# A one-core layer (S5 scan, retention, 32 experts): small matmuls of the trunk laid beside dense ones, GpSimd's work between taps and scan given to other engines, the gate tables placed behind the first rows

**Profile.** The page is one execution under the profiler, slowest core; times in us unless marked ns, Lnnn a source line. Parts: engine busy times, 40 slices in busy tenths (PEclk is TensorE's granted clock), DMA queues, the critical chain, the costliest instruction groups (busy, mean ns, idle before and its releaser), DMA issues.

```text
span 1751.8 us, 23707 instructions
## 1 busy us (share of the span) xinstructions
PE 1675.0 (96%) x8158; PEld 1401.1 (80%) x8158; DVE 1294.4 (74%) x1028; ACT 1028.5 (59%) x831; POOL 447.2 (26%) x411
## 2 busy tenths in 40 slices
PE   6999999999993899999999999999999999999995
PEld 5899878888891688888888888888888888888883
DVE  5532632044526898999899999999899989998995
ACT  4212222052213577777777777777777777777773
POOL 4818996000003012211121112111211121111211
PEclk9979999599996899999999999999999999999997
DMA  5212122023254699999999999999999999999982
GB/s 198 74 47 96 52 72 97 0 88 144 97 203 182 257 363 377 362 376 368 365 377 371 372 371 356 380 372 370 366 369 370 362 373 368 378 372 366 371 322 102
DMA packets 75364, 477.66 MB, mean 273 GB/s; under 512 B 12832, under 2 KB 12960, under 8 KB 21120
## 3 DMA queue, kind: packets, MB, share of 16 engines
q1 hardware_dynamic: 62208, 448.11, 67.0%
q0 software_dynamic: 9808, 17.99, 4.3%
q10 hardware_dynamic: 3312, 11.06, 1.7%
HBM read 470.15 MB, written 23.07 MB: 282 GB/s over the span
## 4 chain that ended last, share of the span: by engine, by line
PE 93%; DVE 2%; DMA 2%; ACT 1%; issue 1%; ACTq 0%; POOL 0%; POOLq 0%; SPq 0%; DVEq 0%
PE bank L1523 20%; PE bank L1524 20%; PE bank L1527 20%; PE bank L1300 15%; PE bank L1317 5%; PE bank L1515 2%; PE bank L1505 2%; PE bank L1511 2%; PE bank L1361 1%; PE bank L1424 1%; PE bank L1422 1%; PE bank L1393 1%; PE bank L1426 1%; PE bank L1382 0%; DMA big<-h_rows,get 0%
## 5 line engine op out<-in xcount | busy, mean ns | idle before, releaser
L1086 DVE TENSOR_TENSOR w_lo<-ring,w_hi 128x2048 fp32r<-128x2048 f32 x384 | 873.0, 2287 | 66.2 <-ACT w_hi L797 57.1
L797 ACT ACTIVATE w_hi<-ring 128x2048 fp32r<-128x2048 f32 x384 | 737.4, 1920 | 258.7 <-PE bank L1527 258.5
L1523 PE MATMUL bank<-w_hi,x_hi 128*128 128x512 f32 x1032 | 403.9, 391 | 0.7 <-DVE x_lo L1201 0.7
L1524 PE MATMUL bank<-w_hi,x_lo 128*128 128x512 f32 x1032 | 403.6, 391 | 0.0
L1527 PE MATMUL bank<-w_lo,x_hi 128*128 128x512 f32 x1032 | 277.0, 390 | 0.0
L1524 PEld LDWEIGHTS bank<-w_hi,x_lo 128*128 128x128 f32 x1032 | 194.5, 188 | 41.6
L1527 PEld LDWEIGHTS bank<-w_lo,x_hi 128*128 128x128 f32 x1032 | 194.4, 188 | 41.1
L1523 PEld LDWEIGHTS bank<-w_hi,x_hi 128*128 128x128 f32 x1032 | 194.7, 189 | 40.0 <-DVE x_lo L1201 1.1
L633 POOL DMA_INDIRECT sums<-big,put x32 | 50.9, 1592 | 667.6 <-ACT big L851 667.6
L1523 PE MATMUL bank<-w_hi,a_hi 128*128 128x512 f32 x512 | 202.1, 395 | 0.0
L1524 PE MATMUL bank<-w_hi,a_lo 128*128 128x512 f32 x512 | 199.4, 389 | 0.0
(11 more groups left out here) (303 smaller groups left out, 2186.0 us busy)
## 6 DMA issues: line engine op xcount, KB each, us to landing
ring<-we SPq DMA_DIRECT2D x389, 1024.0 KB, 7.3
ring<-wt SPq DMA_DIRECT2D x33, 1024.0 KB, 4.8
big<-x ACTq DMA_DIRECT2D x8, 512.0 KB, 6.9
h_rows<-big ACTq DMA_DIRECT2D x4, 512.0 KB, 5.9
sums<-big ACTq DMA_DIRECT2D x4, 512.0 KB, 6.1
big<-sums SPq DMA_DIRECT2D x4, 512.0 KB, 5.5
out<-big SPq DMA_DIRECT2D x4, 512.0 KB, 2.7
big<-dmask SPq DMA_DIRECT2D x1, 1024.0 KB, 9.0
```

Source lines behind the costliest of these rows:

```text
L797: act.activation(w_hi[hi_slot(s)], ring[:, ring_slot(s), :], ACT.Copy).then_inc(w_rounded, 1)
L1086: TT(w_lo[slot], ring[:, slot, :], w_hi[hi_slot(s)].bitcast(F32), ALU.subtract).then_inc(w_split, 1)
L1523: MM(dst, hi[:, k0 + k, :], w_h[:, k, :], start=(first and k == 0), stop=False)
L1524: MM(dst, lo[:, k0 + k, :], w_h[:, k, :], start=False, stop=False)
```

**Timings so far.**

- time, median of 3: 1750.32 us (1749.78 to 1751.78)
- profiled execution: its time, its span: 1753.65 us, 1751.8 us
- TensorE busy: 1675.0 us (96%)
- VectorE busy: 1294.4 us (74%)
- ScalarE busy: 1028.5 us (59%)
- GpSimd busy: 447.2 us (26%)
- mean granted clock of TensorE: 0.956

**Task.**

```python
proj = rms_norm(x, norm_mix_g) @ w_in
u, q, k, v, g_ret, gate_a, gate_b = split(proj)     # widths 512, 512, 512, 1024, 1024, 1024, 1024
# S5: x_l = a * x_(l-1) + f * (b @ u_l); y_l = re(c @ x_l) + d_skip * u_l   (32 groups of 16 channels, 64 states)
z = gelu(y); y_s5 = z * sigmoid(z @ w_glu + b_glu)
q, k = rotary(q), rotary(k) * DK ** -0.5            # 4 heads
ret = head_group_norm(retention(q, k, v))           # scores (q k^T) * decay, then @ v
y_b = (silu(g_ret) * ret) @ w_branch_ret
x = x + (sigmoid(gate_a) * (y_s5 @ w_branch_s5) + sigmoid(gate_b) * y_b) @ w_out
h2 = rms_norm(x); top 4 of 32 experts by h2 @ router_w, softmax gates
x = x + sum(gate * (clamped_swiglu(h2 @ w1[e] + b1[e]) @ w2[e] + b2[e]))
out = rms_norm(x, norm_final_g)
```

**Patch.** The small jobs of the trunk are put among the dense ones. `channel_major` gets a hook `aside(m, k)`, called behind each k tile: the taps go beside k2 and k3, the turns of the heads (`rT`) beside g2, g3, g4 and g7, the outputs beside gb1 to gb4, their turns beside gb5 to gb7; `ua` and `ub` go between parts of q, and `xs` behind v0. The taps are taken for both groups of a pair at once, with a second layout of c (`s5cc`) that holds zeros where the other group stands, negated by ScalarE. SyncE issues the eight transfers of the taps, ScalarE does the copy into `m0T`, and GpSimd clears their place before the taps are there. The first chunk of weights is loaded without waiting for x. GELU, rounding and split of z go by quarters. The tables of the gates are made behind the first item's first two chunks instead of ahead of them; the loads of the second expert's first chunks wait for the first gather, some buffers change place (`spare`, `u_t`, `l_t`, `a_t`, `pick`), and the rounding of a third chunk stands ahead of the first rows.

```diff
+JOBS.extend([("q0", "V"), ("q1", "V")])
 _jobs("ua", BT, "A")
+JOBS.append(("q2", "V"))
 _jobs("ub", 4, "V")
-_jobs("q", HEADS, "V")
-_jobs("k", HEADS, "V")
+JOBS.extend([("q3", "V"), ("k0", "V"), ("k1", "V")])
 _jobs("hT", 8, "A")
-_jobs("kb", 2, "V")
-_jobs("xs", 4, "V")
 for _h in range(HEADS):
     JOBS.extend([(f"v{2 * _h}", "A"), (f"v{2 * _h + 1}", "A")])
+    if _h == 0:
+        _jobs("xs", 4, "V")
     if _h:
         JOBS.extend((f"in{2 * _h - 2 + j}", "V") for j in range(2))
     JOBS.extend((f"sc{4 * _h + j}", "V") for j in range(4))
 JOBS.extend([("g0", "A"), ("g1", "A"), ("in6", "V"), ("in7", "V")])
-JOBS.extend((f"g{_i}", "A") for _i in range(2, KD))
-_jobs("rT", KD, "V")
+TURNED_BESIDE = {2: 0, 3: 2, 4: 4, 7: 6}
+for _i in range(2, KD):
+    if _i in TURNED_BESIDE:
+        JOBS.extend((f"rT{TURNED_BESIDE[_i] + j}", "V") for j in range(2))
+    JOBS.append((f"g{_i}", "A"))
 _jobs("ga", KD, "A")
-_jobs("ys", 4, "V")
-_jobs("yc", BT, "A")
+JOBS.append(("gb0", "A"))
+for _i in range(4):
+    JOBS.extend([(f"gb{_i + 1}", "A"), (f"ys{_i}", "V")])
+JOBS.extend((f"yc{_i}", "A") for _i in range(4))
+JOBS.append(("gb5", "A"))
+JOBS.extend((f"yc{_i}", "A") for _i in range(4, BT))
+JOBS.append(("gb6", "A"))
 _jobs("yd", 4, "V")
-_jobs("gb", KD, "A")
+JOBS.append(("gb7", "A"))
...
+        c_pair = ring[:, 11, 0:1024].rearrange("p (a n) -> p a n", a=2)
...
-        u_t, l_t, a_t = (big[5][:, i * NC5:(i + 1) * NC5] for i in range(3))
+        u_t, l_t, a_t = (big[0][:, CH + i * NC5:CH + (i + 1) * NC5] for i in range(3))
         a_hi, a_lo = (rounded(f"a_{n}", "big2", (2 + i) * D, FT, P) for i, n in enumerate(("hi", "lo")))
-        pick = rounded("pick", "big5", 3 * NC5, P)[:, :]
+        pick = rounded("pick", "big0", CH + 3 * NC5, P)[:, :]
...
-        spare = big[4][:, CH:2 * CH].bitcast(BF16)
+        spare = big[0][:, 0:CH].bitcast(BF16)
...
-            sp.wait_ge(x_in[NT - 1], 16)
             for n in range(N_TRUNK):
                 if n >= len(T_SLOTS):
                     sp.wait_ge(*full(LAST_USE[n - len(T_SLOTS)]))
                 sp.dma_start(ring[:, t_slot(n), :], wt[n]).then_inc(landed[t_slot(n)], 16)
-                if n == 1:
+                if n == 0:
+                    sp.wait_ge(x_in[NT - 1], 16)
+                if n == 2:
                     sp.dma_start(decay, dmask).then_inc(dec_in, 16)
+                if n == C_V + 2:
+                    sp.wait_ge(*emptied("kb0"))
+                    sp.wait_ge(m0_zero, 1)
+                    for r in range(BT):
+                        rows = GRP * (r + 1)
+                        sp.dma_start(m0r[0:rows, r, :], k7[P - rows:P, :]).then_inc(m0_in, 16)
...
+            sp.wait_ge(moved, 16)
...
-            pool.tensor_scalar(s5in[:, 1, :], s5in[:, 3, :], -1.0, 0.0, ALU.mult, ALU.add).then_inc(neg_c, 1)
...
-            pool.wait_ge(*full("kb1"))
+            pool.wait_ge(*full("ub3"))
+            pool.memset(big[5][:, :], 0.0).then_inc(m0_zero, 1)
+            pool.wait_ge(*full("kb0"))
...
-            pool.wait_ge(*emptied("kb1"))
-            pool.wait_ge(*full("ub3"))
-            pool.memset(big[5][:, :], 0.0).then_inc(m0_zero, 1)
-            pool.wait_ge(m0_zero, 1)
-            for r in range(BT):
-                n = GRP * (r + 1)
-                pool.dma_start(m0r[0:n, r, :], k7[P - n:P, :]).then_inc(m0_in, 16)
-            pool.wait_ge(m0_in, 16 * BT)
-            pool.wait_ge(*full("xs3"))
-            pool.tensor_copy(m0T.rearrange("p g (r c) -> p g r c", r=BT),
-                             m0r.rearrange("p r (g c) -> p g r c", g=NG)).then_inc(m0_ready, 1)
             pool.wait_ge(m0_ready, 1)
...
+            act.dma_start(ring[:, 11, 0:1024], s5cc).then_inc(cc_in, 16)
...
+            act.wait_ge(cc_in, 16)
+            act.activation(c_pair[:, 1, :], c_pair[:, 1, :], ACT.Copy, scale=-1.0).then_inc(neg_c, 1)
...
+                if c == 0:
+                    act.wait_ge(m0_in, 16 * BT)
+                    act.wait_ge(*full("xs3"))
+                    act.activation(m0T.rearrange("p g (r c) -> p r g c", r=BT),
+                                   m0r.rearrange("p r (g c) -> p r g c", g=NG), ACT.Copy).then_inc(m0_ready, 1)
...
+            for k in range(5):
+                gate_b(k)
+            for r in range(4):
+                state_rows(r)
+            gate_b(5)
+            for r in range(4, BT):
+                state_rows(r)
+            gate_b(6)
+            for c in range(4):
+                act.wait_ge(*emptied(f"yd{c}"))
+                step(act.activation(zT[:, c, :], zT[:, c, :], ACT.Gelu_apprx_tanh))
+                act.activation(z_hi[:, c, :], zT[:, c, :], ACT.Copy).then_inc(z_rounded, 1)
             act.dma_start(b2_s, b2).then_inc(moe_in, 16)
             act.dma_start(gvec, g_ffn.partition_broadcast(P)).then_inc(gf_in, 16)
-            step(act.activation(zT[:, :, :], zT[:, :, :], ACT.Gelu_apprx_tanh))
-            act.activation(z_hi[:, :, :], zT[:, :, :], ACT.Copy).then_inc(z_rounded, 1)
             act.wait_ge(*emptied("rT7"))
             for h in range(2):
                 act.activation(gs_hi[:, 4 * h:4 * h + 4, :], gs[:, 4 * h:4 * h + 4, :], ACT.Copy)\
                     .then_inc(gated_rounded, 1)
-            for k in range(KD):
-                act.wait_ge(*full(f"gb{k}"))
-                act.activation(sigb[:, k, :], bk(f"gb{k}")[:, :], ACT.Sigmoid).then_inc(act_emptied, 1)
-                if k % 2:
-                    round_chunk_t(C_GB + k // 2 + 2)
+            gate_b(7)
...
-            round_first(3)
             act.wait_ge(w_used, 1)
             round_first(4)
             act.wait_ge(w_used, 2)
+            act.wait_ge(sum_out, 16 * NT)
...
+            def token_blocks():
+                for i in range(4):
+                    dve.wait_ge(*full(f"ub{i}"))
+                    dve.tensor_copy(ub[:, 8 * i:8 * i + 8, :].rearrange("p g j -> p (g j)"),
+                                    bk(f"ub{i}")[:, :]).then_inc(dve_emptied, 1)
+
+            def taps():
+                dve.wait_ge(*full("kb0"))
+                dve.tensor_copy(k7, bk("kb0")[:, :]).then_inc(dve_emptied, 1)
...
+                    if (name, h) == ("q", 2):
+                        token_blocks()
+                    if (name, h) == ("k", 3):
+                        taps()
...
+            split_chunk_t(C_G + 2)
             for k in range(KD):
+                if k in (4, 6):
+                    split_chunk_t(C_G + 1 + k // 2)
...
+            def split_z(c):
+                dve.wait_ge(z_rounded, c + 1)
+                TT(z_lo[:, c, :], zT[:, c, :], z_hi[:, c, :].bitcast(F32), ALU.subtract).then_inc(z_split, 1)
...
+            dve.wait_ge(sum_out, 16 * NT)
...
             split_first(2)
+            gates()
             split_first(3)
+            gate_tables()
             n = dve.value_load(item_e[0:1, N_ITEMS + 1:N_ITEMS + 2], min_val=E, max_val=N_ITEMS)
...
-            def channel_major(name, c0, rhs, k_tiles, first, jobs=None):
-
+            def channel_major(name, c0, rhs, k_tiles, first, jobs=None, aside=None):
 
                 r_hi, r_lo = rhs
                 per = CH // k_tiles // P
                 for m in jobs or range(sum(1 for j, _ in JOBS if j.rstrip("0123456789") == name)):
-                    if m % per == 0:
-                        w_h, w_l = chunk(c0 + m // per, k_tiles)
+                    w_h, w_l = chunk(c0 + m // per, k_tiles)
                     b = start(f"{name}{m}")
                     cols = slice((m % per) * P, (m % per + 1) * P)
                     for k in range(k_tiles):
                         for n, (w, r) in enumerate(((w_h, r_hi), (w_h, r_lo), (w_l, r_hi))):
                             last = MM(b[:, :], w[:, k, cols], r[:, k, :], start=(k == 0 and n == 0),
                                       stop=(k == k_tiles - 1 and n == 2))
-                    last.then_inc(bank_full, 1)
+                        if k == k_tiles - 1:
+                            last.then_inc(bank_full, 1)
+                        if aside:
+                            aside(m, k)
...
+            channel_major("q", C_Q, hT, KD, None, range(2))
...
+            channel_major("q", C_Q, hT, KD, None, range(2, 3))
...
-            channel_major("q", C_Q, hT, KD, None)
-            channel_major("k", C_K, hT, KD, None)
+            channel_major("q", C_Q, hT, KD, None, range(3, 4))
+            channel_major("k", C_K, hT, KD, None, range(2))
...
+
+            def taps(m, k):
+
+                b, gp = bk("kb0"), KD * (m - 2) + k
+                for n, w in enumerate((pbr, pbi)):
+                    last = MM(b[:, gp * 2 * GRP:(gp + 1) * 2 * GRP], w[:, gp, :, :].rearrange("p m c -> p (m c)"),
+                              c_pair[:, n, gp * 2 * GRP:(gp + 1) * 2 * GRP], start=(n == 0), stop=(n == 1))
+                if gp == GP - 1:
+                    last.then_inc(bank_full, 1)
+
+            start("kb0")
+            channel_major("k", C_K, hT, KD, None, range(2, 4), taps)
+
```

(205 more changed lines are left out.)

19 lines of the change are left out of this document (9 added, 10 removed).

**Estimate beforehand.** The prediction took TensorE to bound the kernel where the change acts. Its terms, 12.5 + 20 + 6 + 2.6 + 5 - 3 - 3 + 3, summed to a 43 us gain; it forecast 1706 us, range 1692 to 1728.

**After the run.** The kernel now needs 2.3% less time.

The changed kernel takes 1708.87 us (median of 4 runs, 1706.91 to 1710.07) beside 1750.05 for the kernel before on the same chip: a ratio of 0.9765, 95% interval 0.9748 to 0.9782, so 41.2 us or 2.35% faster. The profiled execution took 1710.07 us with a span of 1708.2, 43.6 us shorter than before. TensorE's mean granted clock went from 0.956 to 0.980, its busy time from 1675.0 to 1635.3 us.

A forecast was written before the change was run, and what follows sets the result against it.

The forecast's parts named there:

- The outputs (20 us, the main term): S5 output matmuls, 50 us at clock 0.53: 32 groups at 0.95 us, 30.4 us, if dense gb matmuls hold the clock.
- The taps (12.5 us): Tap matmuls, 21.7 us at clock 0.62: half as many, beside dense k2 and k3, taken at 9 us, saving 12 to 13.
- GpSimd should end well ahead: GpSimd's last part before the outputs: begins some 15 us earlier, loses moves and copy; TensorE reaches the outputs some 20 us earlier.
- The strongest opposite way: Dense gb and k matmuls at half speed beside small ones, more z and gate stalls, near 1760 us; slower given 0.05.
- The turns of the heads (6 us): Head transposes and the wait behind them, 3.5 us idle and a low clock after: spread over g, give back about 6 us.
- the states and turns of the outputs (5 us): States' matmuls and outputs' turns, behind the two slow stretches at the low clock: an estimated 5 us more saved.
- The turning of u: TensorE idle 2.6 us in 43 to 50 us while u is turned: now covered by q, saving 2.6 us.
- z behind its own chain (3 us): z now comes right behind its own GELU and split: a cost put at 3 us.
- -3 for the gates: Gate matmuls, 1.49 us and about as much again, hidden before, go onto TensorE's path: a cost of 3 us.
- +3 for the gather: The 8.22 us gather loses its neighbours in the queues and may give 3 us back.
- The expert loop was left as it is: The expert loop: left unchanged, with no term in the sum.

**Why the prediction of 1706 us was right, and which of its terms were not.**

The prediction summed to a gain of 43 us; the time fell by 41.2 (1750.05 to 1708.87 us) and the span of the profiled executions by 43.6. Taken from the 1750.3 us of the kernel before, that sum gives 1707.3 and not 1706 us; the 1.3 us between have no term. That the total came so near is in part luck: the misses of single terms, told below, have both signs and cancel.

**The outputs (20 us, the main term) were right, and so was the reason.** The main cause of the gain is that small float32 matmuls no longer pull TensorE's clock down. In a block of their own, the 96 matmuls of the outputs ran at a granted clock of 0.53 and took 50 us; laid beside dense matmuls three to three (the mix) they run at 1.00 and cost 30.9 us (52.7 less 21.8 for the dense ones). With only the outputs put back in a block the clock fell to 0.50 and the kernel took 1729.8 us instead of 1708.9. The cost of 0.95 us for a group of three, read from the few groups ahead of the fall, is what it costs in the mix. That the dense matmuls would hold the clock was an assumption: no row of the kernel before showed such a mix, and with half as many dense matmuls it failed, as told below. TensorE: Matmul & The Clock Gate, a page of the Trainium skill, says under "What's actually happening" that the gate passes a part of the pulses by how busy TensorE has been, throttled by default and released by activity. The trace agrees as to dense matmuls, which raised the clock from 0.51 to 1.00 behind a wait. The block of small ones lost it although the profile shows TensorE busy without a gap, so a full busy share in the profile does not tell that the clock will stay up.

**The taps (12.5 us) gave 14.2, but the clock is the smaller part of it.** With the taps in one block, already half as many, they took 10.4 us against 21.7 before and 7.6 in the mix, and the kernel took 1712.6 us. Some 11 us come with the halved count, taken in this order.

**"GpSimd should end well ahead" was right, and far more hung on it than the prediction saw.** Before the change GpSimd ended its scan at 293.4 us, 3.4 us ahead of the outputs at 296.8. Now it ended at 264.4, and TensorE came to the outputs at 279.9. With the clearing, the eight transfers and the copy put back into GpSimd's chain the scan ended 20.6 us later, TensorE waited 6.1 us, and the kernel took 1758.3 us. That is 49.4 us for a wait of 6.1, and the rest is all but explained by the mix, which then ran at the lower clock to its end (94 us against 53). With 24 dense matmuls put between that wait and the mix the kernel took 1724.5 us, though TensorE waited 11.7 us. So this mix held the clock that it started at and did not raise it.

**The strongest opposite way, a mix at the lower clock that ends near 1760 us, was a real one.** It came about in full behind the wait (1758.3 us), and in part with the dense share halved to three dense matmuls for six small ones (1737.5 us, the clock at 0.50 after 3.5 us without any wait). The change lies on the right side of both limits; the prediction had no row that told where they are.

**The turns of the heads (6 us) and the states and turns of the outputs (5 us)** gave 5.0 and 3.7 us.

**The turning of u was wrong: 2.6 us of gain predicted, 1.2 us lost.** When the turn of the state matrices begins, the changed kernel is 1.1 us ahead, but at the end of u it had been 2.3 us ahead (40.6 against 42.9). Of these 0.7 us are an earlier start of u, and the other 1.6 us a clock of 1.00 at the start of u, where the profiled execution of the kernel before shows 0.66 from 19 to 24 us; no term stood for either. Putting q behind u covers ScalarE's copies but brings q0 ahead of its weights: TensorE waits 3.3 us for the chunk's split. ScalarE comes to that chunk only behind the sine of the angles, for which it waits 9.15 us on VectorE. Before, the turns of u stood in that time. The row of 43 to 50 us told what was idle, not what else had become ready.

**z behind its own chain (3 us) cost 1.1 us.** The split by quarters leaves waits of 0.45 and 0.18 us.

**Around the first gather the terms were set at -3 for the gates and +3 for the gather; they came to about zero (-2.5 up to its issue, +3.9 in it, -1.3 behind it), by a way that was partly another.** The gather itself gained 3.8 us (8.22 to 4.39); that this is due to the loads that now wait for it was not tried alone. The gates' matmuls lie on TensorE's path and took 2.6 us there, a wait of 0.72 among them, close to the 3 predicted. Only 1.3 us are left at the second item, as the first item's matmuls behind the gather ran at the lower clock for 1.4 us instead of 6.0, which no term stood for. What was not foreseen either is 2.0 us ahead of the gather: with the gate tables gone from their place, VectorE's 2.29 us split of a weight chunk follows at once, and GpSimd's copy of 128 indices took 2.20 us beside it instead of 0.19. With the split held back the copy took 0.19 us again, but the gather's issue met the split and the gain shrank to 0.5 us, no difference in time (1708.9 us). The Trainium skill's GPSIMD Engine Reference, under "8. Key points", says that GpSimd shares its memory interfaces with VectorE and contends with VectorE instructions that have two SBUF inputs; the split has two, and the trace agrees: the copy ended within 0.05 us of the split.

**The expert loop was left as it is**, as said: the gain at its second item was 42.3 us and at the end of the span 43.6.

**What to carry to other kernels.**

Where a stretch of small matmuls shows a low granted clock with TensorE busy, price it at full clock from its first instructions and lay it among dense ones. One to one in number (512 columns against 64) held the clock here; one to two lost it and cost more than the block, so try the mix in the kernel itself before relying on it. The mix here kept the level at which it started, so put dense matmuls, not the mix, behind any wait, and keep slack on whatever releases it: with some 20 us of steps put back on GpSimd, a wait of 6.1 us cost 49. And when work is taken out from between a producer and GpSimd, look at which VectorE instruction moves up beside GpSimd's next one.

**What the runs showed of the hardware that had not been expected.**

- The same mixed instructions (three dense matmuls, three small ones, 32 times) took 53 us at a granted clock of 1.00 or 94 us at 0.50, by the level at the start. After 6.1 us without a matmul they stayed low throughout. After a wait of 11.7 us and 24 dense matmuls, of which the first ten or so ran at the lower clock, they stayed high.
- The clock fell with TensorE busy without a gap: in the block of outputs after 3.7 us, and in the mix with half the dense share after 3.5 us.
- In three places a GpSimd instruction that started just behind the start of VectorE's split of a weight chunk (two inputs in SBUF, 2.29 us) did not end before it. A copy of one number on each partition, in the changed kernel, took 2.20 us instead of 0.19 and ended 0.05 us behind the split. With the split held back, the issue of an indirect transfer took 2.57 instead of 1.28 and ended 1.15 us behind it. In the kernel before, a multiply that takes 0.62 us when nothing is beside it took 2.71 us beside such a split and ended 0.48 us behind it:

```profile
142.23 2.28 DVE L918 TENSOR_TENSOR w_lo<-ring,t_hi 128x2048 fp32r<-128x2048 f32 x1
...
142.28 2.71 POOL L521 TENSOR_TENSOR bb<-ring 128x256 f32<-128x256 f32 x1
```

In each of the three the end lies behind the split's by about the instruction's own time alone, as if it had done its work only then.
